# FFN down products in plain fp32 instead of three products of split parts, in a hybrid attention block on eight cores

### What does this kernel compute?

```python
hn = rms_norm(h, ffn_norm_w[l])
up = causal_depthwise_conv(hn @ w_up[l], ffn_conv_w[l], ffn_conv_b[l])   # 1024 -> 2 * 2816, 3 taps
a, gt = jnp.split(up, 2, axis=-1)
h = h + (jax.nn.silu(gt) * a) @ w_down[l]                                # 2816 -> 1024
```

### Which lines change?

The down products use the raw unit and the unsplit gated values in one plain fp32 product. The splits of the down weights and of the gated values go. The down units become "native" units: they are loaded in the order of the step that uses them, behind its up units, and hold their place until TensorE has used them. The `up_act_hi` and `up_dve_lo` calls are dropped, and `gated` gets three buffers (`G_BUFS`) in place of two.

```diff
         if st.what == "up":
-            st.down_units = [Unit("w", (("down", st.c), j), st.it, st.it + 1, st.it + (1 if st.c < NU // 2 - 3 else 2), None, True) for j in range(2)]
-            splits += st.down_units
+            used = st.it + 1 if st.c < NU // 2 - 3 else n_steps - 1
+            st.down_units = [Unit("w", (("down", st.c), j), used, used, used) for j in range(2)]
+            for before in steps:
+                if before.what == "up" and before.down_units and before.down_units[0].slot == st.it and before is not st:
+                    units += before.down_units
+            if st.it == n_steps - 1:
+                units += st.down_units
...
         def up_dve_gate(dve, st):
             b = st.c % FFN_BUFS
             dve.wait_ge(up_silu, st.c + 1)
-            if st.c >= FFN_BUFS:
-                dve.wait_ge(g_lo, st.c - 1)
-            nc.vector.tensor_tensor(gated[:, b], conv_up[:, b, 0:2], silu_g[:, b], ALU.mult).then_inc(up_gated, 1)
-
-        def up_act_hi(act, st):
-            act.wait_ge(up_gated, st.c + 1)
             if st.c >= G_BUFS:
-                act.wait_ge(split_used, UPS[st.c - G_BUFS].down_units[-1].m + 1)
-            nc.scalar.copy(g_t[0][:, st.c % G_BUFS], gated[:, st.c % FFN_BUFS]).then_inc(g_hi, 1)
-
-        def up_dve_lo(dve, st):
-            dve.wait_ge(g_hi, st.c + 1)
-            nc.vector.tensor_tensor(g_t[1][:, st.c % G_BUFS], gated[:, st.c % FFN_BUFS],
-                                    g_t[0][:, st.c % G_BUFS].bitcast(F32), ALU.subtract).then_inc(g_lo, 1)
+                dve.wait_ge(native_used, UPS[st.c - G_BUFS].down_units[-1].i + 1)
+            nc.vector.tensor_tensor(gated[:, st.c % G_BUFS], conv_up[:, b, 0:2], silu_g[:, b], ALU.mult).then_inc(up_gated, 1)
 
         def down_pe(pe, st):
-            pe.wait_ge(g_lo, st.c + 1)
+            pe.wait_ge(up_gated, st.c + 1)
             if st.c == 0:
                 wait_banks(pe, 4, 5)
             for j, e in enumerate(st.down_units):
-                pe.wait_ge(w_lo, e.m + 1)
+                wait_entry(pe, e)
                 for kk in range(UNIT_K):
-                    mm = three(psum[:, 4 + j, :], [half[:, st.c % G_BUFS, kk] for half in g_t], unit_parts(e, kk),
-                               st.c == 0 and kk == 0, st.c == len(UPS) - 1 and kk == UNIT_K - 1)
-                mm.then_inc(split_used, 1)
+                    mm = nc.tensor.matmul(psum[:, 4 + j, :], gated[:, st.c % G_BUFS, kk], raws[e.place][:, kk, :],
+                                          start=st.c == 0 and kk == 0, stop=st.c == len(UPS) - 1 and kk == UNIT_K - 1,
+                                          skip_group_check=True)
+                mm.then_inc(native_used, 1)
```

More of the change, by code:

```diff
@@ L530, in build_program @@
         o += FFN_BUFS * 2 * OWN * 4
[L531 to L534, removed]
+        gated = at("gated", o, [G_BUFS, 2, OWN])
+        o += G_BUFS * 2 * OWN * 4
         h_sq = at("h_sq", o, [KT, ROWS])
@@ L589, in build_program @@
             sem(n) for n in ("h_done", "h_squared", "h_total", "h_rooted", "h_inverted", "h_masked", "hn_done", "h_turned", "h_copied"))
-        up_base, up_taps, up_freed, up_silu, up_gated, g_hi, g_lo = (
-            sem(n) for n in ("up_base", "up_taps", "up_freed", "up_silu", "up_gated", "g_hi", "g_lo"))
+        up_base, up_taps, up_freed, up_silu, up_gated = (
+            sem(n) for n in ("up_base", "up_taps", "up_freed", "up_silu", "up_gated"))
         out_ready, out_stored = sem("out_ready"), sem("out_stored")
@@ L1944, in _ @@
                         up_act_silu(act, prev)
-                        up_act_hi(act, prev)
                     if feature(it - 1, "q"):
@@ L2091, in _ @@
                         up_dve_gate(dve, prev)
-                        up_dve_lo(dve, prev)
                     if feature(it - 1, "q"):
@@ L2144, in _ @@
                     cols = slice(j * CW, (j + 1) * CW)
-                    dve.wait_ge(split_used, UPS[-1].down_units[j].m + 1)
+                    dve.wait_ge(native_used, UPS[-1].down_units[j].i + 1)
                     nc.vector.tensor_tensor(out_sb[:, cols], psum[:, 4 + j, :], h_rows[:, cols], ALU.add).then_inc(out_ready, 1)
```

### What did one profiled run look like?

The page is one execution under the profiler, slowest core; times in us unless marked ns, Lnnn a source line. Parts: engine busy times, 40 slices in busy tenths (PEclk is TensorE's granted clock), DMA queues, the critical chain, the costliest instruction groups (busy, mean ns, idle before and its releaser), DMA issues.

```text
span 457.7 us, 7896 instructions; the slowest of 8 cores (451.7 to 457.7 us)
## 1 busy us (share of the span) xinstructions
PE 445.4 (97%) x3170; PEld 403.5 (88%) x3170; DVE 231.5 (51%) x499; ACT 188.1 (41%) x348; POOL 60.5 (13%) x92
## 2 busy tenths in 40 slices
PE   8899999999999999998899999999999999999996
PEld 8687777999778869998899989989989999999995
DVE  2534464246542997379662701253215744455553
ACT  4676673126225554573113111582014533554341
POOL 1085422415236000000000002000000000000000
PEclk9999999999999999999799999999999999999999
DMA  7999866274645699215999993829885999999501
GB/s 220 316 330 266 222 222 174 62 235 139 214 148 185 199 304 327 93 52 185 304 329 336 319 341 121 267 94 324 293 300 164 329 330 357 334 321 334 182 2 46
DMA packets 32624, 106.61 MB, mean 233 GB/s; under 512 B 5403, under 2 KB 6827, under 8 KB 32555
## 3 DMA queue, kind: packets, MB, share of 16 engines
q1 hardware_dynamic: 31436, 101.92, 68.5%
q10 hardware_dynamic: 1152, 4.19, 2.9%
HBM read 105.53 MB, written 0.55 MB: 232 GB/s over the span
## 4 chain that ended last, share of the span: by engine, by line
PE 87%; DVE 5%; DMA 4%; ACT 3%; issue 1%; SPq 0%; ACTq 0%
PE psum L1129 41%; PE psum L855 10%; PE psum L857 10%; PE psum L856 10%; PE psum L1481 5%; DMA raw<-w_units 4%; PE psum L1522 4%; PE psum L1073 2%; DVE wlo L707 1%; PE psum L780 1%; DVE conv_up L1783 1%; ACT whi L696 1%; PE psum L1177 1%; ACT conv_up L1772 1%; DVE wlo L703 0%
## 5 line engine op out<-in xcount | busy, mean ns | idle before, releaser
L1129 PE MATMUL psum<-own,raw 128*128 128x130 f32 (+1 forms) x720 | 88.2, 281 | 2.9 <-DMA raw<-w_units 2.0
L1129 PEld LDWEIGHTS psum<-own,raw 128*128 128x128 f32 x720 | 85.8, 192 | 3.7 <-DMA raw<-w_units 2.2
L1129 PEld LDWEIGHTS psum<-hn,raw 128*128 128x128 f32 x656 | 74.7, 191 | 1.6 <-issue 1.0
L1129 PE MATMUL psum<-hn,raw 128*128 128x130 f32 x656 | 75.1, 275 | 0.8 <-DVE hn L1753 0.8
L855 PE MATMUL psum<-wlo,x_hi 128*128 128x512 f32 x132 | 54.4, 412 | 1.4 <-DVE wlo L707 1.4
L857 PE MATMUL psum<-whi,x_lo 128*128 128x512 f32 x132 | 51.7, 392 | 0.0
L856 PE MATMUL psum<-whi,x_hi 128*128 128x512 f32 x132 | 51.5, 390 | 0.0
L1783 DVE SCALAR_TENSOR_TENSOR conv_up<-psum,vecs,conv_up 128x128 f32<-128x128 f32 x88 | 24.8, 344 | 41.6 <-ACT conv_up L1772 41.2
L707 DVE SCALAR_TENSOR_TENSOR wlo<-raw,first_sb,whi 128x512 fp32r<-128x512 f32 x42 | 30.2, 769 | 17.7 <-ACT whi L696 17.7
L855 PEld LDWEIGHTS psum<-wlo,x_hi 128*128 128x128 f32 x132 | 24.8, 188 | 9.1 <-DVE wlo L707 2.6
L1561 DVE SCALAR_TENSOR_TENSOR conv_sum<-u,vecs,conv_sum 128x130 f32<-128x130 f32 x120 | 32.2, 348 | 0.0
(11 more groups left out here) (275 smaller groups left out, 677.3 us busy)
## 6 DMA issues: line engine op xcount, KB each, us to landing
raw<-w_units SPq DMA_DIRECT2D x152, 512.0 KB, 7.4
first_sb<-w_units SPq DMA_DIRECT2D x14, 512.0 KB, 8.2
raw<-x_rows SPq DMA_DIRECT2D x8, 512.0 KB, 14.1
x_class<-x_classes ACTq DMA_DIRECT2D x8, 512.0 KB, 13.5
raw<-x_tiles SPq DMA_DIRECT2D x5, 512.0 KB, 13.3
s_att<-bias_lines SPq DMA_DIRECT2D x24, 64.0 KB
first_sb<-x_tiles SPq DMA_DIRECT2D x2, 512.0 KB, 13.6
raw<-mem_rows SPq DMA_DIRECT2D x2, 512.0 KB, 8.6
```

Of the source, the lines that this page charges most:

```text
L1129: mm = nc.tensor.matmul(block(st.pair, f, 0, st.rows, st.rows), raws[e.place][:, kk, f * P:(f + 1) * P], rhs[:, k, 0:st.rows], start=k == ...
```

### What were the times without the change?

| what | value |
|---|---|
| time, median of 3 runs | 459.01 us (457.93 to 473.73) |
| the profiled execution's own time | 459.73 us |
| its span on the slowest core (core 4) | 457.7 us |
| spans of the 8 cores | 451.7 to 457.7 us |
| granted TensorE clock, mean of each core | 0.992 to 1.0 |
| TensorE busy | 445.4 us (97%) |
| VectorE / ScalarE / GpSimd busy | 231.5 / 188.1 / 60.5 us |
| bytes moved by DMA | 106.61 MB |
| up steps, first matmul to last | 344.2 to 445.7 us |

### What happened to the run time?

Slower: a run takes 1.5% more time than it did.

| | before | after |
|---|---|---|
| time, median of 10 runs | 459.64 us | 466.23 us |
| ratio to before, 95% interval | | 1.0149 (1.0127 to 1.017) |
| span of the profiled execution, slowest core | 457.7 us | 463.1 us |
| first normalised tile (`hn`) to start of the last addition, each of the 8 cores | 110.80 to 110.84 us | 117.19 to 117.20 us |
| TensorE busy | 445.4 us | 450.7 us |

The fourth line is the cleanest measure. The cores reach the feed-forward part at different moments, from 337.7 to 343.7 us in the kernel before and about the same after, so spans of cores are spread by 5 to 6 us. But from the first `hn` tile on, all eight take the same time to within 0.04 us, and that time grew by 6.36 us.

The account below looks back on a forecast made before the run. TensorE was taken to bound the feed-forward part: dearer down products add 7.2 to 8.3 us over 11 steps, the end returns 0.2 to 0.5, summing to +6.7 to +8.1 us. Forecast 466.3 us, range 463.5 to 468.8.

Parts of the forecast that it names:

- step one: Down products: at 1.72 ns a column, one plain fp32 product of 512 columns costs 0.85 to 0.88 us against 0.69.
- strongest rival: Down products: a wide fp32 product takes at most 0.69 us, steps keep their length, whole 458.5 us; no separate chance given.
- step two: Up steps: ScalarE and VectorE are about half idle, so dropped splits, about 1.1 and 1.2 us a unit, are off the path.
- step three: Last down step: the wait for the low half of the gated values goes, giving back 0.2 to 0.5 us.
- the sum: Whole kernel: 7.2 to 8.3 us more over 11 steps, less 0.2 to 0.5 at the end, makes +6.7 to +8.1.
- lasting stall: Weight loads in up steps: places held longer let fewer loads run ahead; no lasting stall expected, a few us if wrong.

### Why was the prediction right?

The forecast was 466.3 us, 463.5 to 468.8; it took 466.23 us.

**The main cause.** The kernel got slower because a plain fp32 product of 512 columns costs TensorE 0.858 us, where the three fp32r products that it replaces cost 0.69 us, and TensorE is the bound of the whole feed-forward part. The stretch from the first normalised tile to the start of the last addition shows it. With three fp32r products put back alone, in the new load order and without splits, it took 109.7 us on each core with a granted clock of 0.99 or more, against 117.2 with plain products: 7.5 us for 44 products. With plain products put alone into the kernel before, splits and load order kept, it took 117.7 against 110.8.

**The price of a wide product, step one.** It was scaled from narrower plain products: 1.72 ns a column, measured on 130 and on 204 columns, gives the upper figure of 0.88 us. The lower one, 0.85, does not come out of that scaling and stood without its working. Measured 0.858 us, so the lower one was nearly it. At 2.4 GHz, the level of the granted clock of 1.00, a plain product took 4.12 clocks a column with 130 columns (0.2234 us) and 4.02 with 512. Four clocks a column would be 0.217 and 0.853 us; what is left over is 7 ns at 130 columns, 10 ns at 204 (0.350 us) and 5 ns at 512. So what is over is small and does not grow with the columns, and scaling the mean per column carried it along and overstated the price a little.

The strongest rival, a wide plain product for no more than the 0.69 us of the three, falls by the same 0.858 us. A row of the kernel before spoke against it already: four plain products of 512 columns side by side, each with 32 columns of weights in place of 128 (line 780, core 4; start us, length us).

```profile
166.91 0.62 PE L780 MATMUL psum<-raw,pairs 128*32 128x512 f32 x2
...
167.36 0.60 PE L780 MATMUL psum<-raw,pairs 128*32 128x512 f32 x2
...
167.90 0.50 PE L855 MATMUL psum<-wlo,x_hi 128*128 128x512 f32 x1
```

Each product leaves two records, the second starts 0.45 us behind the first, and the next work starts 0.99 us behind it. An estimate of twice 0.45 us is 0.90 us for a wide product, near the 0.858 us and far from 0.69.

The Trainium skill, FP8 and Floating Point Precision, section TensorE Precision Notes, says that true fp32 makes four passes through the array, one for each pairing of high and low parts. By that rule, with one clock of 2.4 GHz for each column of a pass, 512 columns would take 0.853 us, an estimate; the trace agrees with 0.858 us. The three products of split parts leave out the pairing of the two low parts.

**Splits off the path, step two.** The prediction took ScalarE and VectorE to be half idle there, with nothing to win on the path from 53.2 us of their work (231.5 to 203.5 us busy on VectorE, 188.1 to 162.9 on ScalarE). In the middle steps that held: with and without splits a step of plain products took 10.58 us, and one of three products 9.91 us.

**The end, step three.** 0.2 to 0.5 us were to come back where the last down step had waited for the low half of the gated values. Measured 0.47 us: three down steps that each cost 0.67 us more would be 2.01 us, and from the last up product to the last addition it took 1.54 us more. The run with plain products and all splits kept had no wait there either, so with plain products the longer down steps ahead fill the gap even where the split is made. With three products and no splits there was none either, so each of the two closes it alone.

**What the sum left out.** The same wait stood at the first down step of the kernel before, 0.3 us, where two weight splits held VectorE for 2.27 us ahead of the first gating product. The prediction put nothing for it. With plain products and the splits kept it stayed; without the splits it went, and 0.26 us before the first down product and 0.25 us in it came back. The sum was +6.7 to +8.1 us, and the stretch grew by 6.36 us, just below it: 7.4 for eleven down steps less 1.0 for both ends, where the prediction took off only 0.2 to 0.5. The predicted total held, since the error is small beside the range, but that it came within 0.1 us is luck: the sum's middle of 7.4 us was 1.0 us too much in the stretch, it was added to 459.0 us where ten runs gave a median of 459.6, and single runs of the kernel after lie between 464.5 and 467.9 us.

**Loads.** No lasting stall was expected from places held longer, and none came: TensorE waited for no load in the stretch, neither with plain products nor with three products in the same load order, at the shorter step of 9.91 us. The row that could mislead is the DMA share of nearly 1.0 in the steps of before. There the queue ran far enough ahead that for 63.3 us of the feed-forward part it waited for TensorE to free places (core 4; total us, times, longest us):

```profile
SPq L680 <- PE psum L1129: 63.3, 32, 6.2
```

The prediction read DMA as busy in nearly all slices of the up steps; in the last two up steps of the kernel before its share was 0.01, as all weights had been loaded by then. Only with one fp32r product in place of each plain one did TensorE wait for loads, 2.6 us in all on the slowest core, after five steps of 8.07 to 8.08 us.

### What carries over to other kernels?

Measure what one instruction costs before counting instructions: at 512 columns one plain fp32 product is dearer than three fp32r ones by about a quarter (0.858 to 0.69 us), so here, with TensorE as the bound and room on the other engines, splitting pays. Other widths were not tried. Work taken off the engines that are not the bound gave back only the waits at the two ends of this pipeline, where nothing covered them; look there, at the first and the last step. A DMA share near 1.0 does not say that the loads are the limit: ask whether the queue waits for free places or the engine waits for data.

### What did the runs show of the hardware?

- The work just behind a wait took longer too. With plain products and the splits kept, the first down step, behind a wait of 0.3 us, took 3.70 us instead of 3.43; in the kernel before it was 3.02 instead of 2.76. In the kernel after, with no wait there, it took 3.44.
- An fp32r product of 512 columns takes 0.23 us when it stands in a chain of three and also when one stands for each down product (0.925 us for four between up products). That is 1.08 clocks of 2.4 GHz a column, 17 ns over one clock a column; a plain one is only 5 ns over four clocks a column. What makes the difference wasn't tried.
- DMA share reads 0.98 to 1.03 over many stretches while the rate moves between 305 GB/s (one fp32r product for each down product, 416.3 to 425 us) and 366 (kernel before, 381.8 to 391.7 us).
